# Gathers and scatters of a mixture-of-experts stage always move all 128 list rows

## The diff under test

The three sizes, the array of token counts, the VectorE copy that fills it, and the value load and branches on GpSimd are gone; every gather and scatter takes the whole list.

```diff
-ROWS_MOVED = (64, 80, P)
...
-            counts = sb(f"counts_{layer}", [P, E], I32, scope=mo)
...
-                nc.vector.tensor_copy(counts[:, :], bank[3][:, TT * E:TT * E + E])
...
-            def pool_rows(pool, r, i, move, sizes=ROWS_MOVED, tokens=None):
-
-                if tokens is None:
-                    tokens = pool.value_load(counts[0:1, bass.ds(r + 4 * i, 1)])
-                if len(sizes) == 1:
-                    move(sizes[0])
-                    return
-                with pool.If(tokens > sizes[-2]):
-                    move(sizes[-1])
-                with pool.Else():
-                    pool_rows(pool, r, i, move, sizes[:-1], tokens)
...
-                def move(n):
-                    pool.indirect_dma_start(out=xg[r % 2][0:n, :], out_offset=None, in_=h_rows, in_offset=bass.IndirectOffsetOnAxis(ap=list_idx[0:n, r % 4:r % 4 + 1], axis=0),
+                def move():
+                    pool.indirect_dma_start(out=xg[r % 2][:, :], out_offset=None, in_=h_rows, in_offset=bass.IndirectOffsetOnAxis(ap=list_idx[:, r % 4:r % 4 + 1], axis=0),
                                                    bounds_check=T - 1, oob_is_err=False).then_inc(gathered[r % 2].sem, 16)
-                pool_rows(pool, r, i, move)
+                move()
...
-                def move(n):
-                    pool.indirect_dma_start(out=moe_sum, out_offset=bass.IndirectOffsetOnAxis(ap=out_idx[0:n, r % 2:r % 2 + 1], axis=0), in_=y[r % 2][0:n, :], in_offset=None,
+                def move():
+                    pool.indirect_dma_start(out=moe_sum, out_offset=bass.IndirectOffsetOnAxis(ap=out_idx[:, r % 2:r % 2 + 1], axis=0), in_=y[r % 2][:, :], in_offset=None,
                                                    bounds_check=T - 1, oob_is_err=False, compute_op=ALU.add).then_inc(scattered.sem, 16)
-                pool_rows(pool, r, i, move)
+                move()
```

## The program it belongs to

```python
def routed_experts(xf, idx, w, w_gate, w_up, w_down):      # xf: (512, 1024) float32
    ...   # the tokens of each expert, padded to blocks of 128; a free slot has token T and weight 0
    def step(acc, inp):
        tok, wt, e = inp
        y = swiglu(x_pad[tok], w_gate[e], w_up[e], w_down[e]).astype(F32) * wt[:, None]
        return acc.at[tok].add(y), None
def swiglu(x, wg, wu, wd):                                 # wg, wu: (1024, 256), wd: (256, 1024)
    return (jax.nn.silu(x @ wg) * (x @ wu)) @ wd
```

## Where the time went without the edit

| | before |
|---|---|
| median time of 3 runs | 2576.42 us |
| profiled execution | 2584.4 us |
| its span | 2582.7 us |
| mean granted TensorE clock | 0.936 |
| TensorE busy | 2317.7 us (90%) |
| VectorE busy | 1811.2 us (70%) |
| ScalarE busy | 1357.8 us (53%) |
| GpSimd busy | 825.4 us (32%) |
| DMA, all queues | 174,997 packets, 534.46 MB |

### One profiled run, no edit

One profiled execution on the slowest core, in us unless ns is written; L12 is line 12 of the kernel. 1 busy time (PEld: TensorE's weight loads), 2 busy tenths in 40 slices (PEclk: granted clock), 3 DMA queues, 4 the chain that ended last, 5 costly groups with the idle time before them and its releaser, 6 DMA issues. The chain is left out here.

```text
span 2582.7 us, 39490 instructions
## 1 busy us (share of the span) xinstructions
PE 2317.7 (90%) x11685; PEld 1862.2 (72%) x11685; DVE 1811.2 (70%) x2757; ACT 1357.8 (53%) x2066; POOL 825.4 (32%) x467
## 2 busy tenths in 40 slices
PE   8989788878979999999999399998799999999992
PEld 6867777667668888888887265576588888888872
DVE  3759555545269999999997222433589999999993
ACT  3332211220258777777777122312377777888882
POOL 0000332210025555555555000000145555555551
PEclk9999899989789999999999599797899999999996
DMA  5321000000279999999998411013599999999993
GB/s 182 98 66 53 1 1 1 1 18 33 102 268 338 339 346 346 342 341 343 343 346 261 160 41 49 1 37 115 181 337 349 349 353 343 348 341 346 336 326 96
DMA packets 174997, 534.46 MB, mean 207 GB/s; under 512 B 23009, under 2 KB 52673, under 8 KB 174657
## 3 DMA queue, kind: packets, MB, share of 16 engines
q1 hardware_dynamic: 148720, 461.82, 49.2%
q0 software_dynamic: 23456, 67.14, 11.3%
q10 hardware_dynamic: 2736, 4.38, 0.5%
HBM read 495.31 MB, written 50.14 MB: 211 GB/s over the span
## 5 line engine op out<-in xcount | busy, mean ns | idle before, releaser
L1206 DVE TENSOR_TENSOR gu_l<-ring,gu_h 128x1024 fp32r<-128x1024 f32 x512 | 728.8, 1461 | 17.3 <-ACT gu_h L1107 6.3
L1107 ACT CAST gu_h<-ring 128x1024 fp32r<-128x1024 f32 x512 | 518.8, 1077 | 15.8 <-DVE y L1223 9.7
L1329 POOL TENSOR_TENSOR down_l<-ring,down_h 128x1024 fp32r<-128x1024 f32 x130 | 316.2, 2432 | 488.3 <-ACT down_h L1115 485.0
L1045 PE MATMUL bank<-gu_h,xgT_l 128*128 128x512 f32 x1024 | 411.8, 402 | 0.0
L1115 ACT CAST down_h<-ring 128x1024 fp32r<-128x1024 f32 x260 | 259.5, 1046 | 284.3 <-PE bank L1076 276.9
L1047 PE MATMUL bank<-gu_h,xgT_h 128*128 128x512 f32 x1024 | 400.8, 391 | 0.0
L1046 PE MATMUL bank<-gu_l,xgT_h 128*128 128x512 f32 x1024 | 399.8, 390 | 0.0
L1339 POOL DMA_INDIRECT xg<-h_rows,list_idx x128 | 142.6, 1114 | 705.4 <-issue 485.9
L1351 POOL DMA_INDIRECT moe_sum<-y,out_idx x128 | 272.7, 2130 | 66.4 <-issue 66.4
L1074 PE MATMUL bank<-down_h,hmT_l 128*128 128x512 f32 x544 | 231.6, 426 | 19.8 <-POOL down_l L1329 19.8
L1047 PEld LDWEIGHTS bank<-gu_h,xgT_h 128*128 128x128 f32 x1024 | 192.4, 188 | 42.4
(11 more groups left out here) (292 smaller groups left out, 3867.1 us busy)
## 6 DMA issues: line engine op xcount, KB each, us to landing
ring<-in_moe_w_gate SPq DMA_DIRECT2D x256, 512.0 KB
ring<-in_moe_w_up SPq DMA_DIRECT2D x256, 512.0 KB
ring<-in_moe_w_down SPq DMA_DIRECT2D x256, 512.0 KB
ring<-in_a_w_in SPq DMA_DIRECT2D x32, 512.0 KB
ring<-in_a_w_out SPq DMA_DIRECT2D x8, 512.0 KB
h_rows<-y SPq DMA_DIRECT2D x8, 512.0 KB, 2.6
moe_sum<-y ACTq DMA_DIRECT2D x8, 512.0 KB, 5.2
resid<-moe_sum SPq DMA_DIRECT2D x8, 512.0 KB, 6.2
```

The costliest lines, as they stand in the source:

```text
L1045: nc.tensor.matmul(out, lhsT=xl, rhs=wh, start=k == 0, stop=False)
L1107: nc.scalar.copy(gu_h[:, c, :, :], gate_up_cols(gate_slot, c * CH // 2, CH // 2)).then_inc(gu_hi.sem, 1)
L1206: nc.vector.tensor_tensor(gu_l[:, c, :, :], gate_up_cols(gate_slot, c * CH // 2, CH // 2), gu_h[:, c, :, :].bitcast(F32), ALU.subtract).th ...
L1329: nc.gpsimd.tensor_tensor(down_l[:, 1, :], ring[:, down_slot, CH:2 * CH], down_h[:, 1, :].bitcast(F32), ALU.subtract).then_inc(down_lo.sem, 1)
```

## Measured

The kernel now needs 4.4% more time.

The changed kernel takes 2695.55 us (median of 4 runs, 2689.35 to 2699.05) against 2579.26 us for the kernel before: a ratio of 1.0438, with a 95% interval of 1.042 to 1.0455. It is 116 us slower, and the forecast range ended at 2,675 us.

What follows compares the result with a forecast made beforehand. TensorE was taken to set the pace in the expert stages, the DMA right beside it. Half of the 59 us for added small packets was let through: 2,576 + 30 = 2,606 us, 8 in 10 between 2,568 and 2,675.

Steps and rivals of the forecast that it cites:

- TensorE sets the pace of the expert stages: In the two expert stages TensorE is busy 49.40 of 50 us, while the DMA engines show a busy share of 1.01.
- Neither the removed branches nor GpSimd's longer instructions reach the end: On GpSimd, idle over 4 us of each 10.6 us expert; with the VectorE copy, given 0 to -3 us.
- The forecast lengths: GpSimd's gathers and scatters with a full list: about 1.8 and 2.5 us, from 1,114 and 2,130 ns.
- 13,400 small packets more: In DMA queue 0, 64 empty rows per transfer instead of 12: 52 more small packets each, 13,400 in all.
- 59 us of every engine's time: DMA cost of the added small packets: 13,400 x 0.07 / 16, or 0.46 us per expert; half let through.
- The strongest way to end not slower: Empty rows dropped before costing DMA engine time, or fitting in the dips; TensorE keeps its pace, time stays at 2,575 us.
- the dips: Moments after each scatter when the DMA engines' activity falls, in which the empty rows might fit.

## Afterwards

### Why the prediction was wrong

The main cause: the kernel is slower because a transfer of the whole list puts nearly all real rows on eight of the sixteen DMA engines (an expert has about 64 tokens, in slots 0 to 63 of its 128). The weight loads then end late: from 1000 to 1350 us ScalarE waited 82 us for weights, and in the kernel before not at all. That the eight loaded engines are the ones that end them late is concluded from the layouts below; the profile does not say which engine took a packet. With tokens laid out over slots 0 to 31 and 64 to 95, all 128 rows still moved, the kernel took 2,563 us instead of 2,696. With tokens in slots 0 to 15, 32 to 47, 64 to 79 and 96 to 111 it stayed at 2,698 us. In the packet records of 900 to 1350 us more than eight of GpSimd's 4 KB rows are in flight 14% of the time before and 13% in the good layout, but 1% in the changed kernel and in the other bad layout, as it would be if eight engines took them one at a time. The scatter is what hurts: with only the scatter taking the whole list the kernel took 2,732 us, with only the gather 2,568 us. The Trainium skill, page DMA: Bandwidth & Descriptors, section on the descriptor swizzle, gives the engine of a partition in a 128-partition transfer as 8 x (partition / 64) + (partition / 4) mod 8, with whole-number divisions. By that rule both bad layouts put eight rows on each of eight engines, and the good one puts four on each of sixteen; the three times agree. Whether the engine itself or the memory port behind it is the limit was not told apart. By the Trainium skill, page SBUF — State Buffer, section on the DMA port swizzle, slots that share an engine in such a transfer also share a port.

The size can be estimated from the packet records. In the changed kernel a weight packet of 4 KB takes 0.159 us (median), as a gathered row does; a row that accumulates takes 0.327 us, twice that. An engine carries 3,072 / 4 / 16 = 48 weight packets per expert, 7.6 us, if the weights lie evenly on all sixteen. In the table, rows are counted on the fullest engines for 64 tokens, and a 64-row transfer is taken to put four rows on each engine. Every sum is an estimate. The measured interval is the mean time between GpSimd's `down_l` instructions, one per expert, from 850 to 1400 us:

| kernel | rows on the fullest engine | weights + scatter + gather, us per expert | measured interval | measured time |
|---|---|---|---|---|
| whole lists, tokens spread evenly | 4 scatter, 4 gather | 7.6 + 1.3 + 0.6 = 9.6 | 10.4 us | 2,563 us |
| only the gather takes the whole list | 4 scatter, 8 gather | 7.6 + 1.3 + 1.3 = 10.2 | 10.4 us | 2,568 us |
| whole lists, tokens 48 and 16 in the two halves | 6 and 6 | 7.6 + 2.0 + 1.0 = 10.5 | 10.7 us | 2,574 us |
| only the scatter takes the whole list | 8 scatter, 4 gather | 7.6 + 2.6 + 0.6 = 10.9 | 12.1 us | 2,732 us |
| the change | 8 and 8 | 7.6 + 2.6 + 1.3 = 11.5 | 11.8 us | 2,696 us |

Where TensorE sets the pace an expert takes 10.4 us (tokens spread) to 10.6 us (kernel before). The first three sums do not pass that and the last two do, as the times say. The change's own excess, about 0.9 to 1.1 us, times 128 experts is 115 to 141 us, against 116 us measured. This agreement should not be trusted far. The sum fails for the scatter alone: it gives 0.3 to 0.5 us, about 40 to 60 us in all, where the loss was 148 us, and it puts that kernel below the change when it came out 36 us above. Medians also leave out the packets that take longer; with mean durations instead (0.183 us for a weight packet, 0.260 us for a row) the change comes to 12.9 us, more than the 11.8 measured. So the layout as the cause is shown, and the price of it per row is only roughly known.

Point by point:

- *TensorE sets the pace of the expert stages, with the DMA right beside it as a second limit.* Right for the kernel before, and the second limit is what took over: in 1000 to 1350 us ScalarE waited 82 us for weights where it had waited for none.
- *Neither the removed branches nor GpSimd's longer instructions reach the end.* Right. With the branches kept and 128 rows in all of them the kernel took 2,688 us, like the change without them. With the longer instructions and the tokens spread evenly it took 2,563 us. The forecast lengths were too large: 1.8 us for a gather that took 1.49, and 2.5 us for a scatter that took 2.09, no longer than before.
- *13,400 small packets more, for the empty rows.* Right in number (13,408).
- *A small packet takes about 0.07 us, 59 us of every engine's time, half of which comes through.* This is the step that failed, in its size and in its kind. It was priced from the mean packet of the queue, 0.20 us, but the 4 KB rows make 286 of the queue's 291 us in that mean. In the packet records a small packet takes 9 ns (median). All small packets of queue 0 together are 12 us of every engine's time after, and 5 us before. The added 7 us, had they all come through, are a small part of the 116, and the evenly spread kernel has them too and lost nothing. The forecast had the right sign by luck: the mechanism that it named hardly exists.
- *Every engine bears the same load.* This was assumed without being said, in dividing by 16 and in reading the DMA share of 1.01, a mean over engines. The change hardly alters what is moved (67.14 and 67.22 MB in GpSimd's queue) but it alters which engine moves it. A 64-row transfer of 64 tokens has no empty rows; a 128-row transfer leaves half of its slots, and with them half of the engines, without data. The mean share fell from 1.01 to 0.92 (1000 to 1350 us) while the DMA became the limit.
- *The strongest way to end not slower: empty rows cost no engine time or fit in the dips, and TensorE keeps its pace.* The first half held, at 9 ns a row. The second did not, because the real rows had moved: TensorE was busy 317 of 350 us where it had been busy 345.

### What to carry to other kernels

Where a fixed-size indirect transfer is only partly filled, ask which DMA engines the filled rows fall on, and lay the list out so that the filled part touches all of them. Here that was one line in a constant table and worth 133 us against the changed kernel, 21 us against the kernel before, of which the whole-list gather by itself gave 16. Read a mean DMA share as a mean: when it drops while engines wait for loads, look for stretches at half before adding bytes. And price the rows of a transfer by kind: the packet of an accumulating row took twice as long as a plain one (0.327 and 0.159 us), and an imbalance that cost the gather nothing cost the scatter 148 us.

### What the runs showed that was not expected

A row past the bounds check is still a packet, of 4 bytes (gather) or 8 bytes (scatter), and takes 9 ns. The page's HBM count adds 4 KB for each: 27.5 MB more read with the whole-list gather and 27.5 MB more written with the whole-list scatter, 6,704 x 4,096 bytes each, while the queue itself moved only 0.08 MB more. The time shows nothing of these bytes: the kernel with the tokens spread evenly has both and is the fastest, 2,563 us.

A gather of the whole list is *better* than one of 64 rows. With the gather alone changed the kernel ran at 2,568 us against 2,584 (ratio 0.9928, 0.9907 to 0.995). With the whole-list scatter the whole-list gather gave 36 us back (2,732 with the scatter alone changed, 2,696 with both). In the packet records, 4,287 of the 16,384 rows took between 0.17 and 0.32 us in the kernel before and 3,616 with only the scatter changed, but 41 to 87 in all kernels whose gather takes the whole list, where a gathered row took 0.159 us. The partitions that the rows land in are not the reason by themselves, as the changed kernel writes its real rows to the same partitions as the kernel before. The weight packets do not settle it either: on average they took 185.7 ns with only the scatter changed and 182.6 ns after the whole change, but 177.6 ns in the kernel before and 177.9 ns with only the gather changed. VectorE's `gu_l` instructions got shorter as well, from 1,461 ns on average in the kernel before to 1,386 with only the gather changed, and from 1,315 with only the scatter changed to 1,274 with both. Why a short gather costs time stays open; no run tried it by itself.
